# A unit matrix turned while TensorE waits, odd tiles filled from slot 63 down, and the first modulation product in column halves

## The chip, the cores and the metric

The kernel runs on one core of one Trainium2 chip. The metric is device time in microseconds, from launch to end, for one inference step. Before the change three runs gave a median of 961.88 us (960.59 to 963.84). Engines are named as in the profile: PE (TensorE matmuls), PEld (its weight loads), DVE (VectorE), ACT (ScalarE), POOL (GpSimd), SP (SyncE, which here only issues DMAs).

## The reference

```python
def block(x, cond, lw, rope, ctx_ckv, ctx_krope):
    mod = jax.nn.silu(cond) @ lw['w_ada'] + lw['b_ada']
    shift1, scale1, gate1, shift2, scale2, gate2 = jnp.split(mod, 6, axis=-1)
    h = rmsnorm(x, lw['norm1']) * (1 + scale1) + shift1
    y, ckv, kr = mixer(h, lw, rope, ctx_ckv, ctx_krope)
    x = x + gate1 * y
    h = rmsnorm(x, lw['norm2']) * (1 + scale2) + shift2
    return x + gate2 * hier_moe(h, lw), ckv, kr

def hier_moe(h, lw):          # 32 experts in 4 groups, top 2 of one group
    ...                       # combine[t, e]: the two weights of token t
    a = jnp.einsum('td,edf->tef', t, lw['w_up'])
    g = jnp.einsum('td,edf->tef', t, lw['w_gate'])
    act = jax.nn.silu(g) * a * combine[:, :, None]
    out = jnp.einsum('tef,efd->td', act, lw['w_down'])
```

There are 640 tokens (512 sample, 128 prompt) of 1024 columns, all in f32. The mixer has a short convolution and a latent attention of 8 heads. Every token goes to 2 of 32 experts, so 1280 rows are dealt out; an expert has 1024 x 256 up and gate weights and 256 x 1024 down weights, 3 MB together, 96 MB for all.

## The kernel before, in words

The program is written by hand for each engine. A wait is a semaphore wait (`wait_ge`), and each engine runs its own list in order.

**Start.** Five tiles of 128 token rows are loaded, squared, scaled and transposed on PE into `xnT` (L1344). The first two of the six modulation rows (shift1, scale1; `b` = 0, 1) are a product of `w_ada` with the conditioning (`ada`, L1320 to L1334): eight pieces `q`, each a 1 MB DMA of 256 input rows by 1024 columns. DVE copies the sums (`mod_out`), PE turns them (`mod_turn`), and DVE makes `shsc` and `gain1` (L1856 to L1863). Then for each of 8 blocks `k` of input columns DVE applies gain and shift (L1872), ACT rounds to the high part, DVE makes the low part (`h_lo`, L1868), and PE multiplies both with the latent weights (L1364 to L1377, three products for each of 5 token tiles; "latent block" below). The weights come in two pieces (`N_LAT`, `N_LAT + 1`), which ACT and DVE split into high and low parts too (`split_lo`, L1829).

**Router.** DVE picks group and experts for all tokens, from L994 to the `mask` at L1001. PE waits for it at L741, then counts. DVE goes on to a slot of each row in its tile (`slot`, L1072), the tile's number (`tile`, L1086), and two 0/1 tables, whose product on PE gives the lists of rows by tile and slot (`full_lists`).

**Experts.** A tile is up to 64 rows of one expert. Tiles are numbered by rank: the first four experts have ranks 0 to 3 (`PRE`), the others follow, those with more than 64 rows first. 35 tiles are written out (`S`), and the last two experts run in a loop of two tiles a pass (L852 to L860), which makes one pass here. POOL gathers a tile's rows by an indirect DMA of 128 rows of 2 KB (64 slots by two column halves; the partition is half*64 + slot), and scatters the result likewise; list entries out of range move nothing. On PE a tile is `up` (L813), `turn` of the next tile's rows (L801), `down` of the tile before (L832) and `act_turn` (L820). DVE multiplies gate and up part (`gate_mul`), copies the turned product (`act_out`), and scales the output by the row's weight and gate2 (`y_out_of`: two operations on `yg`, then `yo`). SP loads the weights of the expert six ranks on as buffers come free (six buffers).

**End.** After the last scatter SP reads the expert rows back (`ya`), PE adds pairs to the residual, and the rows are normalised and stored.

Of the kernel before, what the change touches and what calls it, by code (L numbers as in the profile page):

```python
# [143 lines left out]
def build(nc, io):  # L144
# [65 lines left out]
    ada_a = [sb(f"ada_a{i}", [P, 2, D], scope=part0) for i in range(6)]  # L210
    part0.close()
# [188 lines left out]
    def hT(t, k):  # L400
        return h_half[t][k // 4][:, k % 4, :]
# [338 lines left out]
    def pe_moe(pe):  # L740
        pe.wait_ge(s_route, MASK)  # L741
# [238 lines left out]
    def dve_moe(dve, link):  # L980
# [92 lines left out]
        slot_table(1, slot)  # L1073
# [12 lines left out]
        link(dve.tensor_add(tile, past, ranked))  # L1086
        link(dve.tensor_tensor(tile_hot[:, :, :], over_n(tile, TILES),
# [75 lines left out]
        with dve.Fori(S + 1, X + (S + 1), 2) as j0:  # L1163
            step(j0, -1)
            step(j0, 0)
# [13 lines left out]
    def _(sp):  # L1179
# [23 lines left out]
        def ada(q):  # L1203
            t, s_in, _ = ada_buf(q)
            if q < N_ADA2:
                if q >= 14:
                    sp.wait_ge(lo_done, q - 13)
                    sp.wait_ge(ada_used, q - 5)
                elif q == 13:
                    sp.wait_ge(ada_used, 12)  # L1210
                elif q >= 6:
                    sp.wait_ge(ada_used, q - 5)
            elif q < N_ADA2 + 4:
                sp.wait_ge(piece_used, 3 if q == N_ADA2 else 4)
            else:
                sp.wait_ge(ada_used, q - 3)
            b, kh = q // 4, q % 4
            sp.dma_start(t[:, :, :], kpc(io["w_ada"][0][kh * 256:(kh + 1) * 256, b * D:(b + 1) * D])
                         ).then_inc(s_in, 16)
# [83 lines left out]
    def _(pe):  # L1303
# [43 lines left out]
        def mod_turn(b):  # L1347

            pe.wait_ge(s_mod, b + 1)
            for e in range(2):  # L1350
                x = pe.transpose(bank[5 - b][:, e * P:(e + 1) * P], mod[b][:, e * P:(e + 1) * P], ident)
            x.then_inc(s_modT, 1)

# [3 lines left out]
        pe.wait_ge(s_xTe, 3)  # L1357
        for q in range(N_ADA1):
            ada(q, bank[6 + q // 4][:, 0:256])
            if q == 5:  # L1360
                mod_turn(0)
        mod_turn(1)

        pe.wait_ge(s_xTe, NT)  # L1364
        for kh in range(2):
            n = N_LAT + kh
            pe.wait_ge(lo_done, n + 1)
            wv = [v3(t, 4, LAT) for t in (hi[n % 2], lo[n % 2])]
            for k in range(4):
                kk = 4 * kh + k  # L1370
                pe.wait_ge(s_hlo, kk + 1)
                for i in range(NT):
                    x = prod(bank[i][:, 0:LAT], [hT(t, kk)[:, i * P:(i + 1) * P] for t in range(2)],
                             [t[:, k, :] for t in wv], kk == 0, kk == KD - 1)
                    if kk == KD - 1 and i < NT - 1:
                        x.then_inc(s_lat, 1)
            x.then_inc(piece_used, 1)  # L1377
# [258 lines left out]
    def _(act):  # L1636
# [30 lines left out]
        for k in range(KD):  # L1667
            act.wait_ge(s_aff, k + 1)
            act.copy(hT(0, k), xnT[:, k, :]).then_inc(s_hhi, 1)
            if k == 2:  # L1670
                split_hi(N_LAT + 1, 4 * LAT)
# [145 lines left out]
    def _(dve):  # L1817
# [28 lines left out]
        dve.tensor_copy(one_b[:, :], cst[:, K_ONE:K_ONE + P]).then_inc(s_tri, 1)  # L1846
        dve.wait_ge(s_vT, 1)
# [6 lines left out]
        mod_out(0, bank[6][:, 0:256])  # L1854
        mod_out(1, bank[7][:, 0:256])
        for b in range(2):  # L1856
            dve.wait_ge(s_modT, b + 1)
            x = dve.tensor_copy(shsc[:, 8 * b:8 * b + 8, :].rearrange("p (g e) s -> p g e s", g=4),
                                bank[5 - b][:, 0:256].rearrange("p (e g r) -> p g e r", e=2, g=4)[:, :, :, 0:2])
            link(x)  # L1860
        link(dve.scalar_tensor_tensor(out=gain1[:, :, :], in0=shsc[:, 8:16, :], scalar=1.0,
                                      in1=vT[:, 16:24].unsqueeze(2).to_broadcast([P, KD, 2]),
                                      op0=ALU.add, op1=ALU.mult))  # L1863
# [302 lines left out]
```

## Time and profile before

| what | us |
|---|---|
| median of 3 runs | 961.88 (960.59 to 963.84) |
| the profiled execution: its time, its span | 964.44, 962.4 |
| PE busy | 886.6 (92%) |
| DVE, ACT, POOL busy | 410.3, 277.5, 111.4 |
| DMA of the hardware queue q1, of the software queue q0 (gathers, scatters) | 181.71 MB, 16.36 MB |
| share of the span on the chain that ended last: PE, DMA, DVE | 78%, 7%, 5% |

The page draws the span as 40 slices of 24 us; a digit is the busy share of a slice in tenths. A busy PE is not PE at its peak: durations overlap, so several instructions in a row are read by their start times. In the timeline a row gives start, duration, engine, line, operation, output<-inputs, shape and count, and in brackets the idle time before it and what ended it. [...]

### The profile page before, as it was taken

The numbers are of one execution on the slowest core, as the hardware profiler recorded it, in microseconds if no ns is written. First come the engines' busy times: TensorE is split into PE (matmuls) and PEld (weight loads), VectorE is DVE, ScalarE is ACT, GpSimd is POOL, SyncE is SP. The second block draws the span as 40 slices with busy tenths as digits, with TensorE's granted clock in tenths as the row PEclk, the third lists the DMA queues.
The fourth block names the chain that finished last, engine by engine and source line by source line (L and its number), as shares of the span: only waits on it lengthen the run. The fifth ranks groups of instructions, "written<-read, shape, count | busy, mean of one in ns | idle before, by whom it ended". The sixth has DMA issues, their size and how long they took to land.

```text
span 962.4 us, 14929 instructions
## 1 busy us (share of the span) xinstructions
PE 886.6 (92%) x6004; PEld 696.3 (72%) x6004; DVE 410.3 (43%) x858; ACT 277.5 (29%) x511; POOL 111.4 (12%) x123
## 2 busy tenths in 40 slices
PE   3699898999989999999999999994999999998886
PEld 3487556888789999999999997883655555554442
DVE  1557345444425343351522184568343444342323
ACT  5246734454330311213022042343111111110122
POOL 0000000000000000000000031021223233322220
PEclk9799988999999999999999999996999999999989
DMA  9943673202112212212221144799999999999928
GB/s 347 365 162 146 222 270 104 68 21 72 64 52 88 70 62 87 87 46 84 87 110 66 66 131 69 232 326 311 407 405 407 406 407 405 403 403 402 381 94 327
DMA packets 83919, 198.83 MB, mean 207 GB/s; under 512 B 11384, under 2 KB 43112, under 8 KB 83608
## 3 DMA queue, kind: packets, MB, share of 16 engines
q1 hardware_dynamic: 76040, 181.71, 52.1%
q0 software_dynamic: 7824, 16.36, 4.6%
q8 instruction: 38, 0.62, 0.3%
q14 instruction: 17, 0.14, 0.0%
HBM read 189.30 MB, written 18.17 MB: 216 GB/s over the span
## 4 chain that ended last, share of the span: by engine, by line
PE 78%; DMA 7%; DVE 5%; SPq 4%; ACT 3%; issue 2%; DVEq 0%; POOLq 0%; ACTq 0%
PE pair L813 12%; PE pair L1313 11%; PE pair L1315 11%; PE pair L1317 11%; PE pair L832 6%; PE pair L1306 5%; PE pair L1307 5%; PE pair L1308 5%; PE pair L1455 3%; PE pair L801 2%; DMA w_ug<-in_w_gate 2%; SPq L510 2%; PE pair L1467 2%; PE pair L1477 2%; DMA ada_b<-in_w_ada 1%
## 5 line engine op out<-in xcount | busy, mean ns | idle before, releaser
L813 PE MATMUL pair<-w_ug,xgT 128*64 128x256 f32 x1184 | 144.4, 399 | 11.2 <-DMA w_ug<-in_w_gate 9.9
L1649 ACT CAST hi<-raw 128x2048 fp32r<-128x2048 f32 (+3 forms) x36 | 63.3, 1757 | 231.6 <-PE pair L1317 202.1
L1829 DVE TENSOR_TENSOR lo<-raw,hi 128x2048 fp32r<-128x2048 f32 (+3 forms) x36 | 78.6, 2182 | 118.4 <-ACT hi L1649 117.8
L813 PEld LDWEIGHTS pair<-w_ug,xgT 128*64 128x64 f32 x1184 | 86.5, 143 | 56.3 <-issue 12.8
L1315 PE MATMUL pair<-hT,hi 128*128 128x320 f32 x512 | 116.7, 309 | 0.0
L1317 PE MATMUL pair<-hT,lo 128*128 128x320 f32 x512 | 116.7, 309 | 0.0
L1313 PE MATMUL pair<-hT,hi 128*128 128x320 f32 x512 | 116.6, 309 | 0.0
L1313 PEld LDWEIGHTS pair<-hT,hi 128*128 128x128 f32 x512 | 85.6, 188 | 0.2 <-issue 0.2
L1317 PEld LDWEIGHTS pair<-hT,lo 128*128 128x128 f32 x512 | 85.7, 188 | 0.0
L1315 PEld LDWEIGHTS pair<-hT,hi 128*128 128x128 f32 x512 | 85.5, 188 | 0.0
L956 ACT ACTIVATE sa<-pair 64x256 f32<-64x256 f32 x37 | 14.1, 380 | 208.7 <-PE pair L813 208.7
L832 PE MATMUL pair<-w_dn,actT 128*64 128x512 f32 x296 | 71.7, 605 | 0.9 <-issue 0.9
L1942 DVE TENSOR_REDUCE stat<-pair 128x1 f32<-128x640 f32 x32 | 26.4, 824 | 84.2 <-PE pair L1455 84.1
L1306 PE MATMUL pair<-hi,hT 128*128 128x512 f32 (+1 forms) x120 | 47.9, 400 | 7.1 <-DVE hT L1868 5.0
L1125 DVE TENSOR_TENSOR act_v<-pair,sa 64x256 f32<-64x256 f32 x37 | 15.4, 416 | 88.8 <-ACT sa L956 88.8
L1307 PE MATMUL pair<-lo,hT 128*128 128x512 f32 (+1 forms) x120 | 46.8, 390 | 0.0
L1308 PE MATMUL pair<-hi,hT 128*128 128x512 f32 (+1 forms) x120 | 46.7, 389 | 0.0
L643 POOL DMA_INDIRECT expert_rows<-yo,lists x33 | 33.3, 1008 | 113.7 <-DVE yo L1139 113.7
L1298 POOL TENSOR_TENSOR hT<-merged,hT 128x640 fp32r<-128x640 f32 x5 | 11.3, 2272 | 302.0 <-ACT hT L1807 302.0
L627 POOL DMA_INDIRECT xg<-h_rows,lists x37 | 37.5, 1013 | 65.4 <-PE pair L801 55.0
L1455 PE MATMUL pair<-kT,qT 96*128 96x320 f32 x128 | 41.2, 447 | 1.7 <-ACT prob L1735 0.9
L1306 PE MATMUL pair<-hT,hi 128*128 128x320 f32 x128 | 42.6, 333 | 0.0
(331 smaller groups left out, 1409.8 us busy)
## 6 DMA issues: line engine op xcount, KB each, us to landing
w_ug<-in_w_up SPq DMA_DIRECT2D x32, 1024.0 KB, 17.6
w_ug<-in_w_gate SPq DMA_DIRECT2D x32, 1024.0 KB, 20.9
w_dn<-in_w_down SPq DMA_DIRECT2D x32, 1024.0 KB, 20.6
raw<-in_w_in SPq DMA_DIRECT2D x20, 1024.0 KB, 5.3
ada_a<-in_w_ada SPq DMA_DIRECT2D x14, 1024.0 KB, 10.2
ada_b<-in_w_ada SPq DMA_DIRECT2D x8, 1024.0 KB, 11.0
ya<-expert_rows SPq DMA_DIRECT2D x5, 1024.0 KB, 9.1
raw<-in_w_conv_out SPq DMA_DIRECT2D x4, 1024.0 KB, 5.3
```

Of the source, the lines that this page charges most:

```text
L627: pool.indirect_dma_start(out=xg[p][:, :], out_offset=None, in_=h2_half, in_offset=bass.IndirectOffsetOnAxis(ap=at, axis=0), bounds_check= ...
L813: x = pe.matmul(bank[2 + d % 2][g * SL:(g + 1) * SL, 0:DE], xgT[d % 2][:, k, h * SL:(h + 1) * SL], w_ug[r][:, g, h, k, :], start=(n == 0), ...
L832: x = pe.matmul(bank[5 + d % 2][c * SL:(c + 1) * SL, :], actT[d % 2][:, f, :], w_dn[r][:, f, c * HD:(c + 1) * HD], start=(f == 0), stop=(f ...
L1306: pe.matmul(out, st[0], mv[0], start=first, stop=False)
L1307: pe.matmul(out, st[0], mv[1], start=False, stop=False)
L1308: return pe.matmul(out, st[1], mv[0], start=False, stop=last)
L1313: pe.matmul(o, st[0], m[0], start=first, stop=False)
L1315: pe.matmul(o, st[0], m[1], start=False, stop=False)
L1317: x = pe.matmul(o, st[1], m[0], start=False, stop=last)
L1455: x = pe.matmul(bank[2 * (n % 2) + c][:, 0:HALF], qh, kT[:, h, c * HALF:(c + 1) * HALF], start=True, stop=True)
L1649: act.copy(hi[n % 2][:, 0:size], raw[n % 4][:, 0:size]).then_inc(hi_done, 1)
L1829: dve.tensor_sub(lo[n % 2][:, 0:size], raw[n % 4][:, 0:size], hi[n % 2][:, 0:size].bitcast(F32)).then_inc(lo_done, 1)
```

## The change

Five things are changed. (1) PE transposes the unit matrix 20 times ahead of the wait for the mask. (2) In the loop of the last tiles `down` of the first tile comes ahead of `up` of the second, with 10 such transposes behind it; DVE ends the first tile there before it begins the second. (3) In tiles with an odd number of 4 or more the slot s becomes 63 - s, by eight more small operations on DVE; the slot table is made behind them. (4) The eight modulation pieces are now 512 input rows by 512 columns: four of them give the first half of the columns of shift1 and scale1, four the second. The latent weights' pieces are loaded behind each half. (5) PE begins the latent blocks when the first half is there, and does the second half's pieces between the first blocks. Its turning is now a product with a table (`both_odd`) that also adds two partial sums.

```diff
     def pe_moe(pe):
+        def keep_busy(out, n):
+            for _ in range(n):
+                pe.transpose(out, ident, ident)
+
+        keep_busy(bank[1][:, 256:256 + P], 20)
         pe.wait_ge(s_route, MASK)
...
             act_turn(j0, -1)
+            down(j0, -1)
+            keep_busy(bank[7][:, 0:P], 10)
             up(j0, 0)
             turn(j0, 1)
-            down(j0, -1)
             act_turn(j0, 0)
             down(j0, 0)
...
-        slot_table(1, slot)
...
+        odd, flip = past, beyond
+        link(dve.tensor_scalar(odd, tile, 0.5, -0.25, ALU.mult, ALU.add))
+        link(dve.tensor_scalar(odd, odd, ROUND, None, ALU.add))
+        link(dve.tensor_scalar(odd, odd, -ROUND, None, ALU.add))
+        link(dve.scalar_tensor_tensor(out=odd, in0=odd, scalar=-2.0, in1=tile, op0=ALU.mult, op1=ALU.add))
+        link(dve.scalar_tensor_tensor(out=odd, in0=tile, scalar=float(PRE), in1=odd, op0=ALU.is_ge, op1=ALU.mult))
+        link(dve.tensor_scalar(flip, slot, -2.0, float(SL - 1), ALU.mult, ALU.add))
+        link(dve.tensor_mul(flip, flip, odd))
+        link(dve.tensor_add(slot, slot, flip))
+        slot_table(1, slot)
...
         with dve.Fori(S + 1, X + (S + 1), 2) as j0:
             step(j0, -1)
-            step(j0, 0)
+            y_out_of(j0, -1)
+            gate_mul(j0, 0)
+            act_out(j0, 0)
...
-        for q in range(N_ADA1):
-            ada(q)
-        for kh in range(2):
-            load(N_LAT + kh, kpc(w_in[kh * 512:(kh + 1) * 512, C_LAT:C_LAT + LAT]), 4, LAT)
+        for hf in range(2):
+            for q in range(4 * hf, 4 * hf + 4):
+                ada(q)
+            load(N_LAT + hf, kpc(w_in[hf * 512:(hf + 1) * 512, C_LAT:C_LAT + LAT]), 4, LAT)
...
+        for q in range(4):
+            ada_half(q)
+        pe.wait_ge(s_xTe, NT)
+        mod_turn(0)
+        latent(0)
+        ada_half(4)
+        ada_half(5)
+        latent(1)
+        ada_half(6)
+        ada_half(7)
+        latent(2)
         mod_turn(1)
+        for kk in range(3, KD):
+            latent(kk)
...
+        mods(0)
...
         for k in range(KD):
+            if k == 4:
+                h_lo(3)
+                mods(1)
             for a, z, s in spans:
                 x = dve.tensor_scalar(xnT[:, k, a:z], xnT[:, k, a:z], gain1[:, k, s:s + 1], shsc[:, k, s:s + 1],
                                       ALU.mult, ALU.add)
             x.then_inc(s_aff, 1)
             if k == 0:
                 split_lo(N_LAT, 4 * LAT)
-            else:
+            if k not in (0, 4):
                 h_lo(k - 1)
             if k == 4:
                 split_lo(N_LAT + 1, 4 * LAT)
```

`mods(hf)` (new, on DVE) waits for four pieces, copies both sums from PSUM, waits for PE's turning, copies shift and scale of four blocks and makes their gain.

PE's list at the loop of the last tiles, in the kernel before. `up` is the product with `w_ug`, `turn` that of `cst` and `xg`, `act_turn` that of `cst` and `act_v`, `down` that with `w_dn`:

```order
L813 MATMUL pair<-w_ug,xgT 64x256 x16
L798 ISA
L801 MATMUL pair<-cst,xg 128x128 x4
L820 MATMUL pair<-cst,act_v 128x64 x2
L807 REGISTER_ALU
L809 REGISTER_ALU
L813 MATMUL pair<-w_ug,xgT 64x256 x16
L801 MATMUL pair<-cst,xg 128x128 x4
L826 REGISTER_ALU
L832 MATMUL pair<-w_dn,actT 64x512 x4
L820 MATMUL pair<-cst,act_v 128x64 x2
L832 MATMUL pair<-w_dn,actT 64x512 x4
```

The same place in the changed kernel:

```order
L819 MATMUL pair<-w_ug,xgT 64x256 x16
L804 ISA
L807 MATMUL pair<-cst,xg 128x128 x4
L826 MATMUL pair<-cst,act_v 128x64 x2
L832 REGISTER_ALU
L838 MATMUL pair<-w_dn,actT 64x512 x4
L744 MATMUL pair<-cst 128x128 x10
L813 REGISTER_ALU
L815 REGISTER_ALU
L819 MATMUL pair<-w_ug,xgT 64x256 x16
L807 MATMUL pair<-cst,xg 128x128 x4
L826 MATMUL pair<-cst,act_v 128x64 x2
```

The first tile's down product moved from behind the second tile's up product to ahead of it, and ten transposes of `cst` stand between them; the second tile's own down product follows as before.

PE's list at the start, before: the modulation pieces (`ada_a`, with their bias rows), the turnings of `mod`, then the first latent product:

```order
L1328 MATMUL pair<-bias,cst 32x256 x4
L1332 MATMUL pair<-ada_a,cond 32x256 x32
L1328 MATMUL pair<-bias,cst 32x256 x4
L1332 MATMUL pair<-ada_a,cond 32x256 x16
L1351 MATMUL pair<-cst,mod 128x128 x2
L1332 MATMUL pair<-ada_a,cond 32x256 x16
L1351 MATMUL pair<-cst,mod 128x128 x2
L1306 MATMUL pair<-hi,hT_0 128x416
```

The same in the changed kernel. The first "..." stands for the rest of latent block 0, the second for block 1, the next two pieces and block 2; `both_odd` is the new turning table:

```order
L1381 MATMUL pair<-bias,cst 32x256 x2
L1385 MATMUL pair<-ada_a,cond 32x256 x16
L1381 MATMUL pair<-bias,cst 32x256 x2
L1385 MATMUL pair<-ada_a,cond 32x256 x16
L1395 MATMUL pair<-both_odd,mod 128x64 x4
L1330 MATMUL pair<-hi,hT_0 128x416
...
L1381 MATMUL pair<-bias,cst 32x256 x2
L1385 MATMUL pair<-ada_a,cond 32x256 x16
...
L1395 MATMUL pair<-both_odd,mod 128x64 x4
```

Half of the 64 products of pieces now stand ahead of the first latent product, the other half between latent blocks 0, 1 and 2, and the second turning behind block 2.

## Rows read from the trace of the kernel before

**Rows 1.** The page: share of DMA engines and GB/s in 40 slices of 24 us.
```profile
DMA  9943673202112212212221144799999999999928
GB/s 347 365 162 146 222 270 104 68 21 72 64 52 88 70 62 87 87 46 84 87 110 66 66 131 69 232 326 311 407 405 407 406 407 405 403 403 402 381 94 327
```

**Rows 2.** Windows, 910 to 925 us: seconds, busy by engine (instructions), PEclk, DMA share, GB/s.
```profile
910.00:912.00 2.00, 1.57 (x10) 0.61 (x9) 1.72 (x4) 0.00 (x0) 0.62 (x2) 1.00 0.89 353
912.00:914.00 2.00, 2.00 (x20) 1.12 (x18) 0.42 (x1) 0.00 (x0) 0.69 (x1) 1.00 0.64 256
914.00:916.00 2.00, 2.00 (x20) 1.16 (x16) 0.00 (x0) 0.00 (x0) 0.33 (x1) 1.00 0.54 211
916.00:918.00 2.00, 1.07 (x8) 0.75 (x6) 0.86 (x3) 0.97 (x2) 0.18 (x1) 1.00 0.50 204
918.00:920.00 2.00, 0.00 (x0) 0.00 (x0) 1.50 (x3) 0.00 (x0) 1.39 (x2) 0.93 0.39 151
920.00:921.00 1.00, 0.51 (x4) 0.34 (x6) 0.27 (x1) 0.00 (x0) 0.00 (x0) 0.50 0.25 98
921.00:925.00 4.00, 4.00 (x22) 2.35 (x20) 0.00 (x0) 0.00 (x0) 1.42 (x3) 0.50 0.09 27
```

**Rows 3.** Timeline, last tiles: start, us, engine, line, operation [idle before, releaser].
```profile
903.69 3.67 PE L813 MATMUL pair<-w_ug,xgT 128*64 128x256 f32 x32 [0.62 <-DMA w_ug<-in_w_gate]
...
912.42 3.67 PE L813 MATMUL pair<-w_ug,xgT 128*64 128x256 f32 x32
...
917.53 0.29 DVE L1143 COPY actT<-pair 128x128 f32<-128x128 f32 x1 [0.49 <-PE pair L820]
...
920.49 6.65 PE L813 MATMUL pair<-w_ug,xgT 128*64 128x256 f32 x32 [3.00 <-DMA w_ug<-in_w_gate]
...
930.37 1.94 PE L832 MATMUL pair<-w_dn,actT 128*64 128x512 f32 x8 [0.43 <-issue]
...
934.58 0.69 DVE L1139 TENSOR_TENSOR yo<-pair,yg 128x512 f32<-128x512 f32 x1 [0.24 <-DVE yg L1133]
```

**Rows 4.** Chain of waits, whole span: start, us, what; the end of the kernel.
```profile
936.13 2.66 DMA expert_rows<-yo,at_s
939.74 9.07 DMA ya<-expert_rows
```

**Rows 5.** Timeline, start of the kernel.
```profile
24.00 3.66 PE L1332 MATMUL pair<-ada_a,cond 128*32 128x256 f32 x64
...
35.22 0.42 DVE L1840 COPY mod<-pair 128x256 f32<-128x256 f32 x1 [7.07 <-PE pair L1332]
...
36.71 0.18 DVE L1861 SCALAR_TENSOR_TENSOR gain<-shsc,vT 128x16 f32<-128x16 f32 x1
...
37.94 1.89 DVE L1829 TENSOR_TENSOR lo<-raw,hi 128x1664 fp32r<-128x1664 f32 x1 [0.21 <-ACT hi L1649]
39.75 0.80 DVE L1872 TENSOR_SCALAR xnT<-xnT,gain,shsc 128x512 f32<-128x512 f32 x2
40.47 0.82 DVE L1868 TENSOR_TENSOR hT<-xnT,hT 128x640 fp32r<-128x640 f32 x1
...
41.43 0.68 PE L1306 MATMUL pair<-hi,hT 128*128 128x416 f32 x1 [5.04 <-DVE hT L1868]
```

**Rows 6.** Chain of waits, 0 to 75 us: end of the latents on PE.
```profile
64.14 0.38 ACT qtok L1678 x2
```

**Rows 7.** Windows at the start of the latents, columns as in rows 2.
```profile
42.00:44.00 2.00, 2.00 (x8) 1.90 (x7) 2.00 (x4) 1.97 (x2) 0.00 (x0) 0.50 0.96 355
```

**Rows 8.** Timeline, one later block of the same product.
```profile
132.08 3.96 PE L1332 MATMUL pair<-ada_b,cond 128*32 128x256 f32 x32
```

**Rows 9.** Timeline, router.
```profile
662.37 0.21 PE L746 MATMUL pair<-mask,tri_b 128*128 128x32 bf16 x1 [6.68 <-DVE mask L1001]
...
673.06 1.42 DVE L1089 TENSOR_TENSOR tile_val<-tile_hot,cst 128x1160 bf16<-128x1160 bf16 x1
...
678.67 0.70 PE L757 MATMUL pair<-tile_val,slot_hot 128*64 128x116 bf16 x20
```

More of the change, by code:

```diff
@@ L1217, in ada @@
             b, kh = q // 4, q % 4
+            if q < N_ADA1:
+                hf, b, kh = q // 4, q // 2 % 2, q % 2
+                c0 = b * D + hf * HD
+                sp.dma_start(v3(t[:, :, :].rearrange("p a c -> p (a c)"), 4, HD),
+                             kpc(io["w_ada"][0][kh * 512:(kh + 1) * 512, c0:c0 + HD])).then_inc(s_in, 16)
+                return
             sp.dma_start(t[:, :, :], kpc(io["w_ada"][0][kh * 256:(kh + 1) * 256, b * D:(b + 1) * D])
                          ).then_inc(s_in, 16)
-        for q in range(N_ADA1):
-            ada(q)
-        for kh in range(2):
-            load(N_LAT + kh, kpc(w_in[kh * 512:(kh + 1) * 512, C_LAT:C_LAT + LAT]), 4, LAT)
+        for hf in range(2):
+            for q in range(4 * hf, 4 * hf + 4):
+                ada(q)
+            load(N_LAT + hf, kpc(w_in[hf * 512:(hf + 1) * 512, C_LAT:C_LAT + LAT]), 4, LAT)
         load(N_UQ, kpc(io["w_uq"][0]), 2, NH * QK)
@@ L1346, in _, with ada_half, mod_turn, latent @@
             x.then_inc(s_xT, 1)
[L1347 to L1351, printed above, removed]
-            x.then_inc(s_modT, 1)
+        def ada_half(q):
+            hf, b, kh = q // 4, q // 2 % 2, q % 2
+            t, s_in, v = ada_buf(q)
+            w = v3(t[:, :, :].rearrange("p a c -> p (a c)"), 4, HD)
+            out = bank[6 + hf][:, b * 256:(b + 1) * 256]
+            group = [[out[64 * odd + 32 * g:64 * odd + 32 * (g + 1), :] for g in range(2)] for odd in range(2)]
+            if kh == 0:
+                for g in range(2):
+                    r = 4 * b + 2 * hf + g
+                    pe.matmul(group[0][g], ident[0:24, r:r + 1].to_broadcast([24, 32]), bias[:, :], start=True, stop=False)
+            pe.wait_ge(s_in, v)
+            for k in range(4):
+                for g in range(2):
+                    x = pe.matmul(group[k % 2][g], cond[:, 4 * kh + k, :], w[:, k, g * 256:(g + 1) * 256],
+                                  start=(kh == 0 and k == 1), stop=(kh == 1 and k >= 2))
+            x.then_inc(ada_used, 1)
+        def mod_turn(hf):
+            pe.wait_ge(s_mod, hf + 1)
+            for b in range(2):
+                for e in range(2):
+                    c0 = b * 256 + e * P + hf * 64
+                    x = pe.matmul(bank[5][:, c0:c0 + 64], mod[b][:, e * P:(e + 1) * P], both_odd[:, :],
+                                  start=True, stop=True)
+            x.then_inc(s_modT, 1)
+        def latent(kk):
+            n, k = N_LAT + kk // 4, kk % 4
+            if k == 0:
+                pe.wait_ge(lo_done, n + 1)
+            wv = [v3(t, 4, LAT) for t in (hi[n % 2], lo[n % 2])]
+            pe.wait_ge(s_hlo, kk + 1)
+            for i in range(NT):
+                x = prod(bank[i][:, 0:LAT], [hT(t, kk)[:, i * P:(i + 1) * P] for t in range(2)],
+                         [t[:, k, :] for t in wv], kk == 0, kk == KD - 1)
+                if kk == KD - 1 and i < NT - 1:
+                    x.then_inc(s_lat, 1)
+            if k == 3:
+                x.then_inc(piece_used, 1)
         pe.wait_ge(s_cond, 1)
@@ L1356, in _ @@
         pe.wait_ge(s_bias, 16)
[L1357 to L1361, printed above, removed]
-        mod_turn(1)
[L1364 to L1377, printed above, removed]
+        for q in range(4):
[9 more added lines that the diff above has]
+        latent(2)
+        mod_turn(1)
+        for kk in range(3, KD):
+            latent(kk)
         for q in range(N_ADA1, 12):
@@ L1853, in _, with mods @@
                               ALU.mult).then_inc(s_xn, 1)
[L1854 to L1863, printed above, removed]
+        def mods(hf):
+            dve.wait_ge(ada_used, 4 * hf + 4)
+            if hf:
+                dve.wait_ge(s_modT, 1)
+            for b in range(2):
+                x = dve.tensor_copy(mod[b][:, :], bank[6 + hf][:, b * 256:(b + 1) * 256])
+            x.then_inc(s_mod, 1)
+            dve.wait_ge(s_modT, hf + 1)
+            for b in range(2):
+                k0 = 8 * b + 4 * hf
+                x = dve.tensor_copy(shsc[:, k0:k0 + 4, :].rearrange("p (g e) s -> p g e s", g=2),
+                                    bank[5][:, b * 256:(b + 1) * 256].rearrange("p (e h g r) -> p h g e r", e=2, h=2, g=2
+                                                                                )[:, hf, :, :, 0:2])
+                link(x)
+            ks = slice(4 * hf, 4 * hf + 4)
+            link(dve.scalar_tensor_tensor(out=gain1[:, ks, :], in0=shsc[:, 8 + 4 * hf:12 + 4 * hf, :], scalar=1.0,
+                                          in1=vT[:, 16 + 4 * hf:20 + 4 * hf].unsqueeze(2).to_broadcast([P, 4, 2]),
+                                          op0=ALU.add, op1=ALU.mult))
+        mods(0)
         dve.wait_ge(s_xTe, NT)
```

4 lines of the change are left out of this document (3 added, 1 removed).

## The prediction

> **What bounds the kernel now.** I read the page's slices first: the 16 DMA engines are full from slice 29 to 37, some 200 us, at 402 to 407 GB/s, and nowhere else for long [rows 1]. So the expert part is fed at the rate of the weights, and what counts there is when the last weights land. Next the windows at its end. Until 910 us the share is full, and then it does not drop to zero but drains for some 13 us: 0.89, 0.64, 0.54, 0.50, 0.39, 0.25, 0.09 [rows 2]. [...] The timeline shows who waits: the last tile's up product starts at 920.49 after 3.00 us of idle for `w_gate`, and then takes 6.65 us instead of the 3.67 of the two tiles before [rows 3], at a granted clock of 0.50, 1.2 GHz [rows 2]. The chain of waits closes with the last scatter (2.66 us) and the read back of the expert rows (9.07 us) [rows 4]. At the start, the first latent product on PE begins at 41.43 [rows 5] and the latents are through at 64.14, when ACT takes over [rows 6]; from there to slice 29 the chain is PE's own work, so a shift at 64 us is carried through.
>
> **Why some DMA engines are behind.** [...] The drain agrees in kind: its area is 2 x (0.89+0.64+0.54+0.50+0.39) + 0.25 + 4 x 0.09 = 6.5 us, so an even deal would end at 916.5 what now ends at about 923.1. [...]
>
> **Term 1, the weights of the last expert.** The down weights (1 MB, 2.6 us at 405 GB/s [rows 1]) are queued behind the gate weights. An even deal lands the gate weights at 916.5 - 2.6 = 914; the remaining lag is (26.9 - 24.8) x 0.67 = 1.4 us, so 915.3, against 920.4 now. The loads before gain somewhat less, as the lag grew along the way: I take 4 us for the two tiles before.
>
> **Term 2, PE up to the last up product.** The up product at 903.69 waited for its weights [rows 3]; 4 us earlier is 899.7. The next came 8.73 us later, without a wait for weights, and that step is unchanged: 908.4. In the loop, from up to the turned activation takes 917.82 - 912.42 = 5.4 us; the down product that is now next takes 1.94; ten transposes at about 0.15 take 1.5. So the last up product can start 8.9 us after the first one: 917.3. That is behind the weights' 915.3, so PE no longer waits there, and with no gap the clock should stay at 2.4 GHz: 3.67 us, to 921.0.
>
> **Term 3, from there to the last output.** Before, two down products, two turns and DVE's end of the tile before stood in between: from 920.49 + 6.65 = 927.1 to `yo` at 934.58 + 0.69 = 935.3 is 8.1 us. Now only the last tile's own chain is left: up end to turned activation 917.82 - 916.09 = 1.7 us, down 1.94, `yo` 0.69 with gaps 0.2, together 4.55 [rows 3]. DVE's two operations on `yg` lie beside the down product, if only just. So `yo` ends at 925.5 instead of 935.3, 9.8 us earlier; the same by a DMA lag taken as counted (9.9 instead of 6.6) is 12. I take 10.1. Behind it scatter and read back are unchanged [rows 4]. PE's residual products (10.6 us from the last down product) now end some 1.4 us behind the first rows read back, but the rows come 2.6 us apart for 13 us, and that is caught up.
>
> **Term 4, the start.** The first half of the modulation needs pieces 0 to 3 only. PE does four pieces in 3.66 us from 24.00; the new pieces are as many and as long. So at about 27.8 the sums are there; two copies of 0.42, the turning (four small products, 0.8), two copies and the gain (each about 0.2) give the gain at 30.0 instead of 36.9. From gain to first latent product takes 41.43 - 36.89 = 4.5 us and that is unchanged (its weights now lie fourth in the queue behind x): 34.6, 6.8 us earlier. What is paid later: the four other pieces with bias (4.3 us) and the turning (0.7) now stand between latent blocks, on PE's path. And DVE is late: after the second turning come two copies and the gain (0.6), one gain-and-shift (0.80), the split of the second weights (1.89), another gain-and-shift (0.80) and the low part (0.82), with gaps 5.0 us [rows 5], before latent block 4 can start; block 3 covers only 2.55 of it. (The eight blocks take 22.7 us, of which 4.6 at 0.50 [rows 7] count half: 20.4, 2.55 each.) So 2.45 us of new stall. Sum: -6.8 + 4.3 + 0.7 + 2.45 = +0.7 us. The bounds: without the fall to 1.2 GHz, which a shorter wait could spare, -1.6; with a second fall in the new stall, +3.
>
> **Edits at nothing.** The 20 transposes (about 3 us) lie in PE's 6.68 us wait for the mask. Behind the mask PE does only small products again before the first tile, so I expect the clock to be low there as before; were it high, the first up product would gain 2 us that the full DMA queue hides. The eight DVE operations are as small as the gain's (0.18 and a gap [rows 5]): 8 x 0.2 = 1.6 us. The last table, ready at 673.06 + 1.42 = 674.5, comes at 676.1, and PE takes it at 678.67, behind the first up product [rows 9]. If that cover were gone, it would cost up to 1.6.
>
> [...] After 40 transposes and no other product, 64 products of pieces ran from 24.00 in 3.66 us, 57 ns each; at 132.08, in a slow stretch, 32 took 3.96, 124 ns each [rows 5, 8]. So after the transposes alone PE was at its fast pace. [...]
>
> **Sum.** -10.1 + 0.7 = -9.4: 964.44 becomes 955.0 for a run like the profiled one (its span 962.4 and 2.0 around it), which stood 2.56 above the median. For the median 961.88 - 9.4 = 952.5.
>
> **Rivals.**
> (A) The weights land no earlier, since the drain has another cause. Then the last up product starts at 920.5, as PE is ready only at about 921 anyway (912.42 + 8.9), the clock holds, and `yo` ends at 920.5 to 921.3 + 3.67 + 4.55 = 929.1: -6.2 + 0.7 = -5.5, 956.4. [...] Chance 0.2.
> (B) As A, and transposes don't hold the clock, so that up takes 6.65: -3.2 + 0.7 = -2.5, 959.4. Chance 0.07.
> (C) The start gains as well, since the clock does not fall there: 950. Chance 0.13.
> (D) Slower: the turned slots burden engines that were behind for other reasons. Then the gate weights land later by the turned lag; with 8 us, at 928.4, PE has idled, up takes 6.65, `yo` ends at 939.6: +4.3 + 0.7 = +5, 966.9. It decides from a landing at 923.4 on. [...] Chance 0.04.
> (E) No difference: gains of the loop eaten by a start that is 5 us slower, with two falls of the clock. 961.5, chance 0.04.
>
> **Numbers.** The forecast has 0.52. Under 0.3% (2.9 us) no change can be told from the measurement's spread. Faster 0.91, same 0.05, slower 0.04. The range takes in C and A and half of B: 946.5 to 959.5.
>
> **What would show it.** In the changed profile: the DMA share drops from full to near nothing within 4 to 5 us at the end of the stream; the last up product waits for no weights, starts near 917 and takes 3.67; `yo` of the last tile ends 8.2 us after its up product's start; the gain at 30, the first latent product at 34.6, a stall of 2 to 3 us ahead of latent block 4, the latents through near 65; the router's clock low as before. It is wrong if the drain stays 13 us long, if up waits for `w_gate` past 920, or if the latents end before 62 or after 68.

## The result, and the profile after

The changed kernel takes 957.96 us (median of 20 runs, 953.13 to 961.79); the kernel before took 961.35 in 20 runs beside it. The ratio is 0.9961, 95% interval 0.9948 to 0.9974: 3.75 us faster, where 9.4 were forecast. The profiled execution took 957.37 us (span 955.3). It is 7.1 us under the profiled one of before, but that one (964.44) stood 2 to 3 us above its kernel's median, which was 961.0 to 962.4 in every later comparison. Below, the microseconds of a comparison are the distance of its ratio from 1, times 961.9.

At the end of the weight stream nearly all came as forecast. Windows of the changed kernel, 910 to 922 us, columns as in [rows 2]. PEclk and "granted clock" are the share of the full TensorE clock that was granted. The traces give it as a share alone: what the recorded texts call 2.4 and 1.2 GHz are granted clocks of 1.00 and 0.50.

```profile
910.00:912.00 2.00, 2.00 (x22) 1.55 (x18) 0.00 (x0) 0.00 (x0) 0.69 (x1) 1.00 1.06 400
912.00:914.00 2.00, 1.34 (x10) 0.75 (x6) 0.63 (x2) 0.97 (x2) 0.19 (x1) 1.00 0.88 346
914.00:916.00 2.00, 1.82 (x8) 0.57 (x8) 1.47 (x4) 0.00 (x0) 1.40 (x2) 1.00 0.74 293
916.00:918.00 2.00, 2.00 (x20) 1.56 (x20) 1.50 (x3) 0.00 (x0) 0.57 (x1) 1.00 0.24 90
918.00:920.00 2.00, 2.00 (x22) 1.35 (x20) 0.98 (x2) 0.00 (x0) 0.67 (x2) 1.00 0.09 29
```

The DMA share begins to fall at 912, is at 0.24 from 916 on and at 0.09 from 918 on, some 6 us later. In [rows 2] it is below full from 910 and comes to 0.09 only behind 921, some 11 us later. The timeline of the same kernel, PE's last tiles and the last output:

```profile
900.05 3.67 PE L819 MATMUL pair<-w_ug,xgT 128*64 128x256 f32 x32 [2.05 <-DMA w_ug<-in_w_gate]
...
908.70 3.65 PE L819 MATMUL pair<-w_ug,xgT 128*64 128x256 f32 x32
...
916.05 1.31 PE L744 MATMUL pair<-cst 128*128 128x128 f32 x10
917.29 3.67 PE L819 MATMUL pair<-w_ug,xgT 128*64 128x256 f32 x32
...
922.81 1.94 PE L838 MATMUL pair<-w_dn,actT 128*64 128x512 f32 x8 [0.43 <-issue]
...
924.88 0.69 DVE L1155 TENSOR_TENSOR yo<-pair,yg 128x512 f32<-128x512 f32 x1 [0.50 <-PE pair L838]
```

The up products stand at 900.05, 908.70 and 917.29 (forecast: 899.7, 908.4, 917.3), the last without a wait for weights, and `yo` ends at 925.57 (forecast 925.5; before 935.27 [rows 3]). But behind it the changed kernel is slower. From the start of that `yo` operation to the end of the span it takes 955.3 - 924.88 = 30.4 us, before 962.4 - 934.58 = 27.8. PE's products of the rows read back show where, first of the changed kernel:

```profile
935.17 3.65 PE L877 MATMUL pair<-ya,mixed 128*64 128x512 f32 x16
...
940.77 1.94 PE L877 MATMUL pair<-ya,mixed 128*64 128x512 f32 x8 [1.95 <-DMA ya<-expert_rows]
...
944.56 1.94 PE L877 MATMUL pair<-ya,mixed 128*64 128x512 f32 x8
...
947.27 1.94 PE L877 MATMUL pair<-ya,mixed 128*64 128x512 f32 x8 [0.77 <-DMA ya<-expert_rows]
```

and of the kernel before:

```profile
943.73 1.94 PE L870 MATMUL pair<-ya,mixed 128*64 128x512 f32 x8 [0.92 <-DMA ya<-expert_rows]
...
946.30 1.94 PE L870 MATMUL pair<-ya,mixed 128*64 128x512 f32 x8 [0.64 <-DMA ya<-expert_rows]
...
948.86 1.94 PE L870 MATMUL pair<-ya,mixed 128*64 128x512 f32 x8 [0.62 <-DMA ya<-expert_rows]
...
952.64 3.65 PE L870 MATMUL pair<-ya,mixed 128*64 128x512 f32 x16
```

Five blocks of 1 MB are read back, and each of these products waits for one. Before, the first three come 2.56 us apart. After, the second one (begun at 936.94, within the first row) and the third are 3.83 apart, with PE idle for 1.95 of them, and the last block is waited for until 947.27, where before the last two stand in one row without a gap. The third view is the list of DMA queues of the changed kernel, for one window of 1 us (937 to 938; packets, MB, share of 16 engines):

```profile
q1 hardware_dynamic: 99, 0.41, 101.2%
q8 instruction: 1, 0.02, 6.4%
```

The read back (q1) fills the 16 engines (101.2%), and among its packets stands one of q8: 16 KB of instructions ("fetch" below), at 937.9, 1.03 us in the packet records, which is the 6.4% of 16 engines in the window. The page counts 39 such packets in the changed kernel and 38 before. This is the one more, and it lies in the middle of the read back. That it is what makes the read back longer is tested below (e5, e12).

At the start, timeline of the changed kernel:

```profile
25.84 0.62 PE L1381 MATMUL pair<-bias,cst 24*32 24x256 f32 x4
26.39 1.93 PE L1385 MATMUL pair<-ada_a,cond 128*32 128x256 f32 x32
29.29 1.08 PE L1395 MATMUL pair<-both_odd,mod 128*128 128x64 f32 x8 [0.97 <-DVE mod L1912]
...
30.80 0.17 DVE L1922 SCALAR_TENSOR_TENSOR gain<-shsc,vT 128x8 f32<-128x8 f32 x1
...
35.20 0.69 PE L1330 MATMUL pair<-hi,hT 128*128 128x416 f32 x1 [4.84 <-DVE hT L1931]
...
56.37 0.42 PE L1330 MATMUL pair<-hi,hT 128*128 128x416 f32 x1 [1.94 <-DVE hT L1931]
...
65.71 0.28 ACT L1730 ACTIVATE qtok<-pair 128x128 f32<-128x128 f32 x1 [5.18 <-PE pair L1332]
```

The gain is there at 30.97 (forecast 30.0), the first latent product at 35.20 (34.6), the stall ahead of block 4 is 1.94 (2.45), and the latents are through at 65.71, 1.57 later than before [rows 6] (forecast +0.7).

### The profile page after: what moved, and what is told of

It reads as the page before. It is cut to its first block and busy times, and to the rows that moved or that the text cites. A ratio compares the mean times of both kernels' runs of the same rounds, so it can differ in the third digit from the quotient of the medians.

```text
span 955.3 us, 15027 instructions
## 1 busy us (share of the span) xinstructions
PE 881.3 (92%) x6046; PEld 695.7 (73%) x6046; DVE 412.9 (43%) x872; ACT 277.8 (29%) x511; POOL 111.6 (12%) x123
## 5 line engine op out<-in xcount | busy, mean ns | idle before, releaser
L819 PE MATMUL pair<-w_ug,xgT 128*64 128x256 f32 x1184 | 137.8, 386 | 8.2 <-DMA w_ug<-in_w_gate 6.9
L819 PEld LDWEIGHTS pair<-w_ug,xgT 128*64 128x64 f32 x1184 | 83.9, 138 | 49.1 <-DMA w_ug<-in_w_gate 7.5
```

The source lines that it names most:

```text
L819: x = pe.matmul(bank[2 + d % 2][g * SL:(g + 1) * SL, 0:DE], xgT[d % 2][:, k, h * SL:(h + 1) * SL], w_ug[r][:, g, h, k, :], start=(n == 0), ...
```

## The experiments

Every comparison is with the kernel before on the same chip, in five rounds. "From `yo` to the end" is always from the start of the last `yo` operation to the end of the span.

### Was the profiled run of before typical (e0)

> The kernel before once more, unchanged. My theory of the miss has three parts: the profiled run of the kernel before was a slow sample of it (3.1 us above the median of its 20 runs, with three up products at 1.2 GHz near the end), the start costs 1.6 us rather than 0.7, and one more block of 16 KB of instructions is fetched over a DMA engine in the middle of the read back (2.6 us). By the first part a second profile of this kernel shows yo of the last tile ending at 930 to 933 and fewer slow up products than 3, and a profiled run nearer 961.4. The rival, that the profiled run was typical and the median is low for another reason, expects yo near 935.3, an up product of 6.65 us again, and the read back 15.5 us from the scatter's landing in both cases.

Ratio 1.0013 (0.9996 to 1.003), as it should be. Its profiled run took 961.13. Timeline of this second trace of the kernel before:

```profile
901.43 5.12 PE L813 MATMUL pair<-w_ug,xgT 128*64 128x256 f32 x32 [2.30 <-DMA w_ug<-in_w_gate]
...
918.16 5.28 PE L813 MATMUL pair<-w_ug,xgT 128*64 128x256 f32 x32 [1.58 <-DMA w_ug<-in_w_gate]
...
930.89 0.69 DVE L1139 TENSOR_TENSOR yo<-pair,yg 128x512 f32<-128x512 f32 x1 [0.24 <-DVE yg L1133]
```

`yo` begins 3.7 us earlier than in [rows 3], but 2.7 of them are there before the experts begin: the first down load behind the router is issued at 649.66 instead of 652.40. From there to the last `yo` it takes 281.2 us here and 282.2 in the first trace, 272.2 in the changed kernel. So half of my theory falls: up products at the lower clock are no accident of one run (three here, of over 5 us, as there). The first trace was late by what came ahead of the experts. Against these two traces the expert part gains 9.0 to 10.0 us. Over all traces it is less. Four traces have the expert part of before (before, e0, e1, e12): 279.7 to 282.2 us, mean 280.9. Four have that of the change (changed kernel, e2, e5, e7): 271.8 to 274.7, mean 273.2. So the gain is 7.7 us on average, and the changed kernel's own trace is one of the good ones: it has no up product of over 5 us near the end, where e2 and e7 have one of 5.36. From `yo` to the end it takes 28.1 us here.

### The start alone (e1)

```diff
-        for q in range(N_ADA1):
-            ada(q)
-        for kh in range(2):
-            load(N_LAT + kh, kpc(w_in[kh * 512:(kh + 1) * 512, C_LAT:C_LAT + LAT]), 4, LAT)
+        for hf in range(2):
+            for q in range(4 * hf, 4 * hf + 4):
+                ada(q)
+            load(N_LAT + hf, kpc(w_in[hf * 512:(hf + 1) * 512, C_LAT:C_LAT + LAT]), 4, LAT)
...
```

> Only the start of the change (modulation in two halves, latent blocks between its pieces), the rest as before. My theory: the latents end at 65.7 as in the changed kernel, 1.6 us later than before; some of it is taken back where the clock's falls at 132 and 155 us come at another point (the changed kernel was only 0.27 us late at 662), so +0.3 to +1.6, about 962.3. The rival, the forecast's +0.7, gives 962.0 and latents at 64.8; a rival by which the start gains gives under 960.5.

Ratio 1.0024 (1.0006 to 1.0043): 2.3 us slower (0.6 to 4.1). The latents end at 67.38. Over all my traces they end at 63.6 to 65.2 (mean 64.4) in ten with the old start and at 65.7 to 67.4 (mean 66.3) in four with the new one. So the start costs 1.9 us at the latents, more than either number expected. It is not made good on the way: the first down load behind the router is issued at 653.3 on average in the same four and at 650.1 in the ten. In this trace the granted clock also fell to 0.50 a second time, from 57.2 to 60.6, behind the new stall of 1.93 us, as the forecast's upper bound for the start had it. In the three others with this start (changed kernel, e5, e6) it did not, behind a stall of 1.94.

### The turned tiles alone (e3)

```diff
-        slot_table(1, slot)
...
+        link(dve.tensor_scalar(flip, slot, -2.0, float(SL - 1), ALU.mult, ALU.add))
+        link(dve.tensor_mul(flip, flip, odd))
+        link(dve.tensor_add(slot, slot, flip))
+        slot_table(1, slot)
```

> Only the turned odd tiles (slots from the other end), the loop's order and the start as before. My theory, that the deal of the slots to the DMA engines sets when the last weights land: the drain lasts 5 us instead of 13, the last gate weights land at about 915.3, the up product waits 1 to 2 us for them and yo ends at 927, so 8 us earlier than in the profiled run before and some 5 earlier than in its median: 956. The rival, that the drain has another cause, expects a drain of 13 us, a wait until 920 and no change, 961.4.

Ratio 0.9957 (0.9939 to 0.9976), 4.1 us faster. The drain is short (0.78, 0.46, 0.20, 0.05 from 912 us on), the last up product starts at 915.35 after an idle of 0.84, takes 3.67, and `yo` ends at 927.16 where I expected 927.

### The opposite: every tile turned (e11)

Against the kernel of e3:

```diff
-        link(dve.tensor_scalar(odd, tile, 0.5, -0.25, ALU.mult, ALU.add))
...
-        link(dve.scalar_tensor_tensor(out=odd, in0=tile, scalar=float(PRE), in1=odd, op0=ALU.is_ge, op1=ALU.mult))
+        link(dve.tensor_scalar(odd, tile, float(PRE), None, ALU.is_ge))
```

> The kernel before with every tile from the third on filled from slot 63 down instead of every odd one. My theory, the deal of slots to the DMA engines: now the last engines have most packets instead of the first, as unevenly, so the drain is 10 to 13 us long again, the last up product waits for weights until 919 to 921, and the median is that of the kernel before, 961.5. A rival, that the turned tiles help by anything else (other rows, other addresses in the table), expects 957 and a drain of 5 us, as with odd tiles turned.

Ratio 0.999 (0.9968 to 1.0012): no gain is shown (3.1 us faster to 1.2 slower), where e3 gave 4.1. Windows of this kernel:

```profile
912.00:914.00 2.00, 1.58 (x15) 0.90 (x10) 0.42 (x1) 0.77 (x2) 0.18 (x1) 1.00 0.67 266
914.00:916.00 2.00, 0.30 (x2) 0.17 (x2) 1.39 (x3) 0.20 (x1) 1.15 (x2) 0.88 0.57 227
916.00:918.00 2.00, 0.73 (x4) 0.54 (x6) 0.83 (x2) 0.00 (x0) 0.29 (x3) 0.50 0.49 193
918.00:920.00 2.00, 2.00 (x12) 1.09 (x10) 0.00 (x0) 0.00 (x0) 1.21 (x2) 0.50 0.24 76
```

and its last up product, from the timeline:

```profile
917.27 6.16 PE L813 MATMUL pair<-w_ug,xgT 128*64 128x256 f32 x32 [2.97 <-DMA w_ug<-in_w_gate]
```

The long drain is back with its stairs of 0.67, 0.57, 0.49, PE waits 2.97 us for weights, and the clock has fallen to 0.50. Four of the eight operations are still there and all rows from tile 4 on are turned, so neither turning as such nor the other addresses bring the gain. What brings it is that turned and unturned tiles alternate. This fits the theory of e3 and e11, a deal of the slots to the DMA engines, but no trace shows which slots go to which engine. The packet records give a time and a size: in the kernel before, the gather whose packets begin at 677.28 us has 14 of 4096 bytes (two rows of 2 KB, 0.16 to 0.17 us), two of 2052 (0.09 to 0.10 us), 48 of 8 bytes and 16 of 4 (0.01 to 0.02 us), and none names its engine. Turning all is not quite the kernel before, though: the last up product starts 265.5 us behind the first down load, with odd tiles turned (e3) 263.5, with none turned 268.1 (before). Why it lies in between is open.

### The loop alone (e4)

```diff
             act_turn(j0, -1)
+            down(j0, -1)
+            keep_busy(bank[7][:, 0:P], 10)
             up(j0, 0)
             turn(j0, 1)
-            down(j0, -1)
```

> Only the last tiles' loop (down product first, ten products of the unit matrix, DVE's order), slots filled from 0 in every tile, start as before. My theory: the weights land at 920.4 as before and the drain is 13 us long; the up product starts at 920.5, takes 3.67 if the clock holds, and yo ends 8.2 us after the start, 928.7: 6.6 us earlier than the profiled run before, 3.5 earlier than its median, 957.8. The rival, that unit products do not hold the clock, gives 6.65 for that up product and 3 us more, 960.8.

Ratio 0.9961 (0.994 to 0.9981), 3.7 us faster. The last up product starts at 921.22 without a wait and takes 3.67; `yo` ends at 929.50 (expected 928.7). Its start is not set by the weights, as I had written, but by PE: it stands 8.59 us behind the one before, as in the changed kernel. `yo` to the end: 28.0.

### Moving the instruction fetch out (e5)

```diff
-        keep_busy(bank[1][:, 256:256 + P], 20)
+        keep_busy(bank[1][:, 256:256 + P], 52)
```

> The changed kernel with 52 instead of 20 products of the unit matrix before the wait for the mask: 64 more PE instructions, 6.2 us of work in a wait of 6.7. It moves nothing but where the 16 KB instruction fetches fall. My theory: in the changed kernel a fetch on one DMA engine falls at 938.4, inside the read back of the expert rows, makes that engine late, and costs 2.5 us at the end (29.7 us from the last yo to the end, where the four other kernels measured have 27.1 to 27.4). 64 instructions earlier it falls ahead of the read back: from the last yo to the end 27.2 us again and a median of 955.6. The rival, that the longer read back comes from the earlier end of the weights or the order of the rows, expects 29.7 us and 958.1.

Ratio 0.9947 (0.9929 to 0.9965), 5.1 us faster than before against 3.75, median 955.44 where 955.6 was expected. The interval overlaps that of the changed kernel (2.5 to 5.0), so it is the trace that shows the step. The fetch is now at 927.7 us, 2.7 us behind the start of the last `yo`. It lies beside the last scatter and not in the read back. From `yo` to the end it takes 29.0 us instead of 30.4. The expectation, which counts from the end of `yo`, had 27.2, and it is 28.3: 1 us is left, and the last scatter took 3.50 us here against 2.86 in the changed kernel.

### Moving a fetch in (e12)

The same means on the kernel before, where no fetch lies in the read back:

```diff
     def pe_moe(pe):
+        keep_busy(bank[1][:, 256:256 + P], 36)
         pe.wait_ge(s_route, MASK)
```

> The kernel before with 36 products of the unit matrix (72 PE instructions, 4.3 us) in its wait of 6.7 us for the mask, nothing else. My theory of the instruction fetch: its 16 KB fetches come 72 instructions earlier and one falls into the read back of the expert rows; from the start of the last yo's operation to the end it takes 30.4 instead of 27.8 to 28.1, and the median is 2 to 2.5 us above before, 964. The rival, that the longer read back belongs to the turned tiles or the new loop, expects 28.0 and 961.5.

Ratio 1.0031 (1.0011 to 1.0051): 3.0 us slower (1.1 to 4.9), by 36 products ahead of a wait. They took 6.74 us and not 4.3, most of them at a granted clock of 0.50, and PE's first product behind the mask starts 10.22 us after the first down load instead of 9.97, so they cost some 0.25 us there. Most of the rest is behind `yo`. From `yo` to the end 960.0 - 929.63 = 30.4, as expected. Timeline of this kernel:

```profile
941.28 1.94 PE L875 MATMUL pair<-ya,mixed 128*64 128x512 f32 x8 [0.63 <-DMA ya<-expert_rows]
...
945.25 1.94 PE L875 MATMUL pair<-ya,mixed 128*64 128x512 f32 x8 [2.03 <-DMA ya<-expert_rows]
...
949.03 1.94 PE L875 MATMUL pair<-ya,mixed 128*64 128x512 f32 x8
...
951.97 1.94 PE L875 MATMUL pair<-ya,mixed 128*64 128x512 f32 x8 [1.00 <-DMA ya<-expert_rows]
```

Its list of queues has one q8 packet in the window from 942 to 943, with the same line as above.

The pattern is that of the changed kernel: PE waits 2.03 us for the third block and 1.00 for the last. The loop and the slots are as before, so the longer read back does not belong to them, and the place of the fetch is what is left. The fetch is one of PE's instructions, since only those were added: with them the last fetch stands at 942.3 us, before at 921.6. Over all 16 traces the cost goes by that place:

| the last fetch, us behind the start of the last `yo` | traces | `yo` to the end |
|---|---|---|
| none between `yo` and the end, or 23 (e10, read back landed) | before, e0, e1, e3, e4, e6, e9, e10, e11 | 27.8 to 28.2 |
| 2.7 (last scatter) | e5 | 29.0 |
| 13.0, 13.2, 12.7 | changed kernel, e7, e12 | 30.4, 30.5, 30.4 |
| 15.9 | e2 | 29.0 |
| 17.8, 18.6 | e14, e13 | 28.6, 29.4 |

Why a packet of 1.03 us makes the last block 2.4 us late stays open. In the packet records of all three traces with a fetch at 13 us, one to three packets of the read back, 5 to 7 us behind the fetch, take 0.6 to 1.5 us instead of 0.16; the nine traces of the table's first line have none above 0.6 there.

### The change without its start (e2)

Against the changed kernel:

```diff
-        for hf in range(2):
-            for q in range(4 * hf, 4 * hf + 4):
-                ada(q)
...
+        for q in range(N_ADA1):
+            ada(q)
...
```

> The change without its start: turned odd tiles, the last tiles' loop and the unit products, the start as before. My theory: the start costs 2.0 us (latents at 67.4 and 65.7 with it, 63.9 to 65.2 without), so 956.1, latents at 64.5, yo of the last tile 272 to 273 us behind the router's first down load, and an instruction fetch still inside the read back, some 10 instructions later than in the changed kernel. The rival, that the clock's falls between 66 and 650 us even the start out, expects 958.1.

Ratio 0.993 (0.9911 to 0.995): 6.7 us faster, 3 us more than the whole change gives; the median of 953.5 is 2.6 under the one expected. The start costs part of that; the fetch, here at 16 us, costs 1.0 instead of 2.4.

### The changed kernel without the unit products (e6)

```diff
-        keep_busy(bank[1][:, 256:256 + P], 20)
...
-            keep_busy(bank[7][:, 0:P], 10)
```

> The changed kernel without any of the 30 products of the unit matrix. My theory: PE then idles about 1.3 us before the last up product, where the unit products stood; that product starts at about 916 (weights landed 915.3); if the clock holds it takes 3.67 and the median is 1.3 us lower from this and another 2.5 lower if the instruction fetch, now 60 instructions later, falls behind the read back: 954.3. The rival, that the unit products keep the clock, gives an up product of 5.0 to 6.65 us, and 957 to 958.

Ratio 0.9937 (0.9919 to 0.9955), 6.1 us faster; median 954.7 where 954.3 was expected. No fetch falls between `yo` and the end of the span. Timeline of this kernel:

```profile
909.70 3.65 PE L818 MATMUL pair<-w_ug,xgT 128*64 128x256 f32 x32
...
917.58 3.67 PE L818 MATMUL pair<-w_ug,xgT 128*64 128x256 f32 x32 [0.47 <-DMA w_ug<-in_w_gate]
```

The last up product comes 7.88 us behind the one before instead of 8.59, and is at full clock without any unit product. So in this loop they give nothing: an idle of 0.47 us did not lower the granted clock of 1.00.

### Do transposes hold the clock (e13, e14)

The last test leaves the forecast's reason untested, so the long wait of the kernel before was filled with transposes alone:

```diff
             act_turn(j0, -1)
+            keep_busy(bank[7][:, 0:P], 16)
             up(j0, 0)
```

> The kernel before with 16 transposes of the unit matrix (2.0 us) ahead of the last up product, in PE's wait for its weights. In all traces with that wait (1.5 to 3.1 us idle, no transposes) this product took 5.04 to 6.65 us. The forecast's theory, transposes count for the clock: it takes 3.67, yo ends 8.2 us after the product's start instead of 9.9 to 11.4, and the median is 1.5 to 3 us lower, 959.5, if no instruction fetch falls into the read back (32 more PE instructions: it should fall behind it or just at its end). The rival, that they don't count: 5.0 to 6.7 us again, 961.9.

> The same with 24 transposes (2.9 us), which fill that wait whole and may reach past it by up to 1.4 us. If transposes count: 3.67 us at full clock with no idle ahead of it; the median is 960, as the product starts 0 to 1.4 us later. If not: 5.0 to 6.7 us, 962 to 963. 48 more PE instructions can bring an instruction fetch to the end of the read back, up to 1 us.

Timeline of the kernel with 16:

```profile
915.21 1.97 PE L743 MATMUL pair<-cst 128*128 128x128 f32 x16
917.10 3.67 PE L817 MATMUL pair<-w_ug,xgT 128*64 128x256 f32 x32
```

3.67 us here and with 24, at a granted clock of 1.00 throughout; in the five traces with that wait left empty (before, e0, e1, e11, e12; 1.50 to 3.12 us of idle) it was 5.04 to 6.65. Not every idle of that length lowers the clock: ahead of the third last up product 2.0 us did in e3 and e10 (it took 5.36) and did not in the changed kernel, e9 and e11 (3.67). So e12 is the closest mate of e13: the two products before start there within 0.05 us of e13's and take as long, and the last one takes 5.36.

The wait for the mask shows the same more strongly. A window of the kernel before, then two of e12, columns as in [rows 2]:

```profile
658.00:660.00 2.00, 0.00 (x0) 0.00 (x0) 1.79 (x7) 0.00 (x0) 0.00 (x0) 0.50 0.84 286
```

```profile
656.00:658.00 2.00, 2.00 (x11) 2.00 (x10) 1.79 (x7) 0.00 (x0) 0.00 (x0) 0.50 0.78 213
658.00:660.00 2.00, 2.00 (x34) 1.83 (x33) 1.58 (x8) 0.53 (x3) 0.00 (x0) 0.97 0.96 269
```

Before, PE idles here at 0.50. In e12 PE did nothing but transposes from 652.74 to 659.39, and the granted clock rose from 0.50 to 1.00 at 658.1. So with nothing but transposes on PE the granted clock stayed at 1.00 in one place (e13) and rose from 0.50 to 1.00 in another (e12).

In the time it brought nothing (1.0, 0.998 to 1.0021; with 24: 1.0014, 0.9998 to 1.0029). With 16, `yo` came 2.7 us earlier than in e0, but the 32 more instructions brought a fetch to 18.6 us behind it, which took 1.4 us back; the rest is within the interval.

### Mending the start (e7)

DVE's split of the second half of the latent weights waits behind the second modulation, though DVE is idle from 39 to 47 us:

```diff
             if k == 4:
                 h_lo(3)
+                split_lo(N_LAT + 1, 4 * LAT)
                 mods(1)
...
-            if k == 4:
-                split_lo(N_LAT + 1, 4 * LAT)
```

> The changed kernel with one DVE operation moved: the split of the second half of the latent weights (1.9 us) stands ahead of the second half of the modulation, in DVE's idle time from 39 to 47 us. My theory: the stall ahead of latent block 4 (2.1 us in the changed kernel) shrinks to 0.3, the latents end 1.8 us earlier, at 63.9, and the median is 956.3. The rival, that this time is lost again at the next clock fall or the next wait, expects 958.1.

The stall ahead of block 4 is 0.31 us and the latents end at 63.86, as expected. But the ratio is 0.9959 (0.9945 to 0.9973), 3.9 us, no more than the changed kernel's 3.75. The interval of each is 1.3 us to either side, so a gain of 1.8 is not excluded, and not shown.

### The parts that pay (e9, e10)

The kernel before with the turned odd tiles and the loop's new order; against the kernel of e2:

```diff
-        keep_busy(bank[1][:, 256:256 + P], 20)
...
-            keep_busy(bank[7][:, 0:P], 10)
```

> The change without its start and without the unit products: turned odd tiles and the down product first, no more. My theory: the start of the change costs 2 us or more, the unit products nothing and give nothing (without them the last up product was at full clock after an idle of 0.47 us), and a fetch of instructions that lay in the read back of the version with the old start (1.0 us) falls behind it. So about 8.5 us under the kernel before, 952.7, with 28.0 us from the start of the last yo's operation to the end. The rival, that the three costs do not add, gives 954.5, as the changed kernel without unit products.

Median 952.37, ratio 0.990 (0.9864 to 0.9937): 9.6 us faster than before (6.1 to 13.1), the fastest median of all. The last up product starts at 915.32 after an idle of 0.49 and takes 3.67; 28.2 us from `yo` to the end.

> The same, with the change's start and with DVE's split of the second half of the latent weights moved into its idle time. By my theory that start stands level with the old one at the latents (63.9 against 63.9 to 65.2), so 952.5 to 953. The rival, that a start in halves costs also behind the latents, expects 954.5.

With the mended start of e7 (e10): median 954.03, ratio 0.9914 (0.9881 to 0.9948), 8.3 us faster (5.0 to 11.4). The latents end at 63.88, against 63.59 in e9 and 64.4 on average with the old start. The first down load behind the router is issued at 651.19 here and at 647.47 in e7, where the old start has 647.7 to 652.4. So even mended, the new start shows no gain.

## Why the prediction was wrong

The forecast was -9.4, the measurement -3.75 (-5.0 to -2.5). It lies inside the range, and the gain is two fifths of the one forecast. Point by point:

- **Term 1** (even deal of the slots, weights 5.1 us earlier): right in kind, somewhat too large. No run shows which engine carries which slots, so the 26.9, 24.8 and 0.67 of this term, and the lag of 9.9 us in term 3, were my estimate, as was a stream that ends at 916.5 us with an even deal. What the runs show in its place is the drain, a DMA share of 0.24 from 916 to 918 us in the changed kernel against 0.50 before [rows 2], and when the last up product starts. Where PE waits for the last gate weights, its product starts 267.3 to 268.5 us behind the first down load with the slots of before (before, e0, e1, e12) and 263.5 to 264.4 with turned odd tiles (e3, e6, e9): 4 us.
- **Term 2** (last up product at 917.3, full clock, no wait): right. The three starts are met to 0.4 us, the last to 0.1, and that closely by luck: the two profiled runs issued their first down load within 0.3 us of each other (652.40, 652.67), where it lies between 647.5 and 654.1 over all traces. That the unit products are what holds the clock there was wrong. They can hold it (e13), but it needed no holding (e6); they cost 8.59 - 7.88 = 0.7 us.
- **Term 3**, first half (`yo` ends 9.8 us earlier, taken as 10.1): right in kind, about 2 us too large. It is 9.0 to 10.0 in the traces that it was read from and checked with, 7.7 over eight traces, and e3 and e4 alone add up to 7.9.
- **Term 3**, second half: this step failed. "Behind it scatter and read back are unchanged" missed by 2.4 to 2.6 us. A fetch of instructions came to lie in the read back. That it is the fetch is shown by e5 (moved out) and e12 (moved in). The rest of that step held: without a fetch the new loop takes 28.0 to 28.2 us from `yo` to the end (e4, e6, e9, e10), the old one 27.8 to 28.1.
- **Edits at nothing**: "The 20 transposes (about 3 us) lie in PE's 6.68 us wait for the mask" is right for PE's time (2.38 us) and wrong for the sum. Their 40 instructions, with 20 of the loop's, move each later fetch forward: the last one stands at 937.9 us, and without these 60 at 955.5 (e6). The clock there was not low as before either: it is at 1.00 to 663.3 in the changed kernel and at 0.50 from 656.9 on before. And where the forecast argued from the start of the kernel, "no other product" was not so: eight bias products, 0.63 us together, stand between the 40 transposes and the products of pieces.
- **Term 4** (start, +0.7): mis-sized; it measured +1.9 at the latents, +3.2 at the first down load behind the router and +2.3 (0.6 to 4.1) alone. In the trace the bias stands in two groups of 0.55 us for four pieces (L1381), and I had counted one: the sums came at 28.3 instead of 27.8, and the four later pieces cost 5.0 instead of 4.3. The small products took 1.08 instead of 0.8; with the idle ahead of them the gain came 1.0 us late. The stall was 0.5 shorter than forecast.
- **Rivals**: none had a fetch. D and E had the right kind of place (DMA, start) and not the mechanism.

The sum from the runs: turned tiles and loop -9.6 (e9), unit products +0.7, fetch +2.4, start +1.9 to +2.3, together -4.2 to -4.6, in the measured interval. But e9 is known to 3.5 us only. By the means over the traces it is -7.7 with the unit products, +2.4 and +3.2 at the router, together -2.1. So the terms are known to 1 or 2 us each, and only the fetch's cost more closely. Not settled: why the fetch costs more than its own 1.03 us, and how much of the start's loss reaches the end.

## What to carry to other kernels

Where the tiles of gathers and scatters are not full, try to alternate the end from which they are filled: here it took 4.1 us off alone (e3), while no gain was seen with all tiles turned (e11). Instructions that "lie in a wait" are not free: here 72 of them in the wait for the mask brought a fetch into the read back and made the kernel 3.0 us slower (e12), and 64 in the changed kernel moved it out again, from 13.0 to 2.7 us behind the start of the last `yo` (e5). If the end of a kernel is a transfer over all 16 engines, look whether an instruction packet lies in it, and shift it with a few PE instructions. Take a part of a change by itself before keeping it: here two parts (turned tiles, the loop's order) gave 9.6 us, and the start, the unit products and their fetch took about 6 of them back. And read a term over several traces where there are some: one pair gave 9 to 10 us for a gain that is 7.7 on average.

## What the runs showed of the hardware

- A 16 KB instruction packet took 1.03 us; with one in the middle of a read back that fills all 16 DMA engines (101.2%) it was 30.4 to 30.5 us from `yo` to the end instead of 27.8 to 28.2 (changed kernel, e7, e12), with one beside the last scatter 29.0 (e5), and 72 more PE instructions were enough to bring one there (e12).
- Transposes of the unit matrix, 16 in 1.97 us, stood where PE idled for 1.50 us in e12: the granted clock stayed at 1.00 (e13), where it fell to 0.50 in e12. 36 of them in a row, in 6.74 us, saw it rise from 0.50 to 1.00 (e12). An idle of 0.47 to 0.84 us ahead of the last up product did not lower it (e3, e6, e9).
